# Query products of the second tile: from the first level of the inverse to levels 2 to 5

## What was changed

The counts of query products at five places change. In `small_products`, of the seven products around the transposes, two rather than one stand in front of the first group's transposes and five rather than six in front of the second group's. In the second tile's level 1, two stand in front of group 0 and none in front of group 1, where there were five and five. In its levels 2 to 5, three stand at the start of each, where there were two in levels 2 and 4 and none in levels 3 and 5. After the second tile's second `chunk_inputs` stand seven rather than six, so one less is left for the end. The total of 96 and their order stay.

```diff
                     if n >= 2:
                         g = n - 2
-                        q_columns(6 if n == 3 else 1)
+                        q_columns(5 if n == 3 else 2)
                         pe.wait_ge(S("mats_read"), 8 * t + 4 * g + 4)
...
                 for g in range(2):
                     if l == 1:
-                        q_columns(5 if t else 3)
-                    if t and l in (2, 4) and g == 0:
-                        q_columns(2)
+                        q_columns((2, 0)[g] if t else 3)
+                    if t and l > 1 and g == 0:
+                        q_columns(3)
                     pe.wait_ge(S("mlev_ready"), (LEVELS - 1) * 2 * t + 2 * (l - 1) + g + 1)
...
             for step, count in ((lambda: chunk_inputs(1, 0), 5), (lambda: chunk_state(1, 0), 8),
-                                (lambda: chunk_inputs(1, 1), 6), (lambda: tile_outputs(1), 0)):
+                                (lambda: chunk_inputs(1, 1), 7), (lambda: tile_outputs(1), 0)):
```

## The computation

```python
z_rwkv = token_shift(proj[..., :RWKV_COLS], rwkv_mu[i])
qkv = proj[..., RWKV_COLS:RWKV_COLS + ATTN_COLS]
y_a = rwkv7_time_mix(z_rwkv, ...)
...
def wkv7_scan(r, decay, k, v, kk, a):
    def step(state, inp):
        r_t, w_t, k_t, v_t, kk_t, a_t = inp
        sa = jnp.einsum('bhij,bhj->bhi', state, -kk_t)
        state = (state * w_t[:, :, None, :]
                 + sa[..., :, None] * (kk_t * a_t)[:, :, None, :]
                 + v_t[..., :, None] * k_t[:, :, None, :])
        y = jnp.einsum('bhij,bhj->bhi', state, r_t)
        return state, y
...
y_b = dilated_mixture_attention(qkv, slopes)
```

## Where the time went without the edit

| | |
|---|---|
| median of 3 runs | 659.88 us (658.7 to 660.28) |
| profiled execution, its own time | 661.48 us |
| its span | 659.7 us |
| PE busy | 599.8 us (91%), 4082 matmuls |
| DVE busy | 268.8 us (41%) |
| ACT busy | 225.7 us (34%) |
| POOL busy | 103.3 us (16%) |
| mean granted TensorE clock | 0.978 of full speed |

### One profiled run, no edit

The page is one execution under the profiler, slowest core; times in us unless marked ns, Lnnn a source line. Parts: engine busy times, 40 slices in busy tenths (PEclk is TensorE's granted clock), DMA queues, the critical chain, the costliest instruction groups (busy, mean ns, idle before and its releaser), DMA issues.

```text
span 659.7 us, 9853 instructions
## 1 busy us (share of the span) xinstructions
PE 599.8 (91%) x4082; PEld 454.9 (69%) x4082; DVE 268.8 (41%) x434; ACT 225.7 (34%) x342; POOL 103.3 (16%) x81
## 2 busy tenths in 40 slices
PE   6999999899999999999999999899999997776895
PEld 4887789688888999988889887544434432322374
DVE  4259862633433643368652464511111111010273
ACT  2522324123303444445556743420212201110474
POOL 1000061241304200015447810000000000000000
PEclk9999999999999999999999999789999998998898
DMA  8533110010032857745351989989999999999901
GB/s 314 219 113 143 65 64 2 9 56 1 1 119 77 316 192 291 257 190 208 113 192 65 370 347 374 385 322 421 421 422 423 421 422 421 422 422 420 406 5 64
DMA packets 23076, 156.57 MB, mean 237 GB/s; under 512 B 2688, under 2 KB 2816, under 8 KB 4608
## 3 DMA queue, kind: packets, MB, share of 16 engines
q1 hardware_dynamic: 23040, 156.06, 60.1%
HBM read 155.00 MB, written 1.05 MB: 237 GB/s over the span
## 4 chain that ended last, share of the span: by engine, by line
PE 62%; SPq 16%; DVE 9%; DMA 5%; POOL 3%; issue 2%; ACT 2%; DVEq 0%; ACTq 0%
SPq L412 10%; PE ps L523 7%; SPq L420 5%; PE ps L590 5%; PE ps L776 5%; PE ps L785 5%; PE ps L819 5%; DMA mem_high<-wd 4%; PE ps L505 4%; PE ps L905 3%; PE ps L965 3%; PE ps L1039 3%; PE ps L656 3%; PE ps L672 2%; PE ps L942 2%
## 5 line engine op out<-in xcount | busy, mean ns | idle before, releaser
L1052 ACT ACTIVATE mem_low<-ps 128x512 f32<-128x512 f32 (+1 forms) x94 | 52.4, 587 | 149.6 <-PE ps L656 39.1
L1386 POOL TENSOR_TENSOR part<-mem_low,part 128x512 fp32r<-128x512 f32 x40 | 56.0, 1400 | 135.9 <-ACT part L1052 133.5
L965 PE MATMUL ps<-mem_low,mem_high 128*32 128x512 f32 x512 | 63.5, 622 | 10.0 <-DMA mem_low<-wgu 9.3
L819 PE MATMUL ps<-part 128*128 128x256 f32 x384 | 50.6, 287 | 0.8 <-ACT mem_high L1052 0.8
L819 PEld LDWEIGHTS ps<-part 128*128 128x128 f32 x384 | 47.3, 191 | 1.1 <-issue 1.0
L590 PE MATMUL ps<-mem_high,mem_low 128*128 128x256 f32 x192 | 45.8, 385 | 1.9 <-DVE mem_low L1505 1.9
L1052 ACT ACTIVATE mem_high<-ps 128x512 f32<-128x512 f32 (+2 forms) x41 | 21.0, 512 | 77.2 <-PE ps L994 34.5
L942 PEld LDWEIGHTS ps<-mem_high 128*128 128x128 f32 x264 | 32.7, 198 | 21.1 <-issue 21.1
L1379 POOL TENSOR_TENSOR mem_low<-mem_low,mem_high 128x512 f32<-128x512 f32 x20 | 27.2, 1379 | 121.9 <-ACT mem_low L1052 109.7
L1052 ACT ACTIVATE part<-mem_low 128x2048 fp32r<-128x2048 f32 x22 | 41.9, 1906 | 12.8 <-DMA mem_low<-stream 12.8
L965 PEld LDWEIGHTS ps<-mem_low,mem_high 128*32 128x32 f32 x512 | 14.2, 111 | 44.5 <-issue 31.9
(11 more groups left out here) (260 smaller groups left out, 936.4 us busy)
## 6 DMA issues: line engine op xcount, KB each, us to landing
mem_low<-wgu SPq DMA_DIRECT2D x64, 1024.0 KB, 23.1
mem_low<-stream SPq DMA_DIRECT2D x41, 1024.0 KB, 4.9
mem_high<-wd SPq DMA_DIRECT2D x16, 1024.0 KB, 25.5
mem_low<-wd SPq DMA_DIRECT2D x16, 1024.0 KB, 21.4
mem_low<-wpg SPq DMA_DIRECT2D x4, 1024.0 KB, 25.9
mem_high<-crw SPq DMA_DIRECT2D x1, 1280.0 KB, 15.7
mem_low<-xT SPq DMA_DIRECT2D x4, 256.0 KB, 4.1
mem_low<-xtok SPq DMA_DIRECT2D x1, 1024.0 KB, 5.2
```

The lines of the kernel that those rows point to most:

```text
L819: m = mm(ps[:, 6, c * T:(c + 1) * T], w_parts[part_slot(n)][wp][:, k, c * P:(c + 1) * P], hT_parts[hp][:, k], start=k + p == 0, stop=k == ...
L965: m = mm(ps[e * SLOTS:(e + 1) * SLOTS, 6], hg[:, k, e * SLOTS:(e + 1) * SLOTS], gu_w[q][j][e // 2][:, e % 2, k % 2], start=k == 0, stop=k ...
L1052: return A(o, i, ACT.Copy, scale=scale)
L1386: ins = Pg.tensor_tensor(low[:, cs], whole[:, cs], high[:, cs].bitcast(F32), ALU.subtract)
```

## A guess before measuring

TensorE was taken as the bound, nearly always busy from 133 us on. Level 1's 1.5 us and 1.6 us at levels 3 and 5 summed to about 3.1 us saved, giving 656.7 us, range 655.0 to 659.3.

## Measured

The edit hardly moved the run time (-0.39%).

The changed kernel took 656.78 us (median of 7 runs, 656.19 to 658.0) against 659.25 us (658.01 to 660.28) of the kernel before beside it: a ratio of 0.9961, 95% interval 0.9948 to 0.9975, so 2.6 us less (1.6 to 3.4). That is faster by 0.39% (0.25 to 0.52), 0.5 us short of the forecast gain of 3.1 us.

A forecast was written before the change was run, and what follows sets the result against it.

The forecast's parts named there:

- the two gains that were added up: Second tile's inverse: level 1's wait for X avoided, net 1.4 to 1.6 us; waits at levels 3 and 5 filled, 1.6.
- Level 1 was to give 1.4 to 1.6 us: Second tile's level 1: the third product's 1.89 us wait for X avoided, less some 0.5 us new idle time.
- the wait for GpSimd's mlev: Level 1, group 1's T1 products: wait for mlev until about 131.4 us, some 0.5 us of new idle time.
- Levels 3 and 5 were to give 1.6 us: Second tile's inverse: three products (1.3 us) in front fill TensorE's 0.8 us wait for VectorE's sum at each level.
- The move around the transposes was to be neutral: Small products, both tiles: moving a product ahead of the transposes changes nothing, since VectorE is behind there.
- A product was priced at 0.43 us wherever it stands: Query products on TensorE: one product (two records) costs about 0.43 us anywhere; their total stays, so no work is saved.
- The gain was to pass to the end: Key projection directly follows the query products on the chain, so the whole gain, about 3.1 us, should reach the end.
- The danger named, the key unit's low part coming late: Second key unit's low part or transfers come late, expert loads hold the end: about 660.5 us; within 0.3%: 0.22.

## Review

### Why the prediction was right about the gain and wrong about where it came from

The change was forecast to save 3.1 us (656.7 us, range 655.0 to 659.3); it saved 2.6 us (656.78 us, ratio 0.9961, interval 0.9948 to 0.9975). That the time came within 0.1 us of the forecast is luck: the kernel before took 659.25 us beside the changed one, 0.6 us less than the 659.88 us that the forecast started from, and of the two gains that were added up one came out over 1 us too large and the other 0.4 us too small. The main cause of the measured gain is that TensorE's two waits for VectorE's sum, at levels 3 and 5 of the second tile's inverse, are filled with query products that used to stand at level 1. Of 2.29 us saved in the trace in one stretch (S, from the second tile's first small product to the first product behind level 5), 2.03 us came from levels 2 to 5. With three products put at each of those levels and level 1 left as it was, the kernel took 658.31 us beside 659.35 us of the kernel before, a ratio of 0.9972 (0.9957 to 0.9986), and with level 1 changed alone (its eight products at levels 2 and 4) 659.05 us beside 659.89 us, not clear of none (0.9970 to 1.0001). The times by themselves leave the share of level 1 wide open, up to 2.0 us; that it is the small one is read from the traces.

- **Level 1 was to give 1.4 to 1.6 us; in the trace it gave 0.26 us.** This is the step that failed. The prediction saw that the third product there opens a bank that waits 1.89 us for VectorE's X, and that the new order avoids it. It also saw the wait for GpSimd's mlev: 0.5 us forecast, 0.36 us listed, and 0.53 us by the starts (group 1's T1 products, L656, came 1.42 us behind group 0's, where eight of them take 0.89 us). It then looked only at the data of the next D products (X ready at about the time they start) and concluded that no more would be lost. But `chunk_inputs(0, 0)`, the products with the recurrence's first state (L703), stands in front of them in TensorE's program, and it waits for a signal that the first state may be read. That state has been zero since the start, but VectorE's program posts the signal behind the whole of its work on the second tile's small matrices. Before, TensorE came too late to notice (the signal at 133.5 us, the products at 137.29); now it idled 1.20 us. With the signal posted earlier in the changed kernel that idle time was gone, the first part of the stretch was 1.31 us shorter, and the kernel took 655.58 us beside 659.89 us.
- **Levels 3 and 5 were to give 1.6 us; they gave 2.03 us.** The mechanism was right and the size too small. The wait was read as the 0.78 us that the timeline of the kernel before lists, but from the start of the D products to the start of the next T1 products TensorE took 2.83 us before (145.79 to 148.62), and 1.89 us to what now follows (141.93 to 143.82): 0.94 us at each of the two levels, of which the listed wait is a part. The T1 products behind the wait also took 0.97 us to the next instruction instead of 0.89, which makes up the rest. The listed wait is 0.16 us too short because it counts from the listed end of the D products, 2.05 us behind their start, where what follows them without a wait starts after 1.89 us. So the starts of two instructions tell more than the idle time listed between them. The Trainium skill (Perfetto Trace Analysis, "Tensor Engine Instruction (MATMUL, LD_WEIGHTS)") says that TensorE's end time in a profile is a model, made from the instruction's size, and not a measurement. The 2.05 against 1.89 us fit that, though neighbouring products that overlap would show the same.
- **The move around the transposes was to be neutral, and was.** With that move and the one product in the tail alone the kernel took 660.06 us beside 659.89 us (ratio 0.9997, 0.9981 to 1.0013), and the stretch 54.78 us instead of 54.77.
- **A product was priced at 0.43 us wherever it stands.** That held: with all eight moved products put where TensorE had no wait, levels 2 to 5 grew from 35.28 to 38.74 us, by 3.46 us or 8 x 0.433.
- **The gain was to pass to the end.** It did. The danger named, the key unit's low part coming late, showed as a wait in the chain (GpSimd's last part ends at 215.86 us, the key products go on at 215.91), and cost 0.20 us: TensorE was 3.62 us ahead of the kernel before at the first key product and 3.42 us at the value projection and at the start of the attention. Of that lead 2.29 us are the stretch's; 0.58 us were there ahead of it, and 0.75 us came behind it, where the kernel before had a granted clock of 0.51 from 180 to 183 us.

Not settled: the version that puts the two products of levels 2 and 4 at levels 3 and 5 saved 1.16 us in that stretch, with no wait left at levels 3 and 5, but its time was 659.73 and 658.86 us, at 0.9995 and 0.9993 of before in two sets of runs (0.9981 to 1.0009 and 0.9980 to 1.0007). A gain of 1.16 us is just inside each interval, and why it did not show is open. It is the one result that speaks against the main cause.

### What to carry to other kernels

Filler work belongs where an engine waits, and only there: the same eight products cost 3.46 us at levels without a wait, and moving them paid, in the traces, almost only at the two levels that had idle time. Before a wait is counted as saved, follow the engine's own program to each next wait, and for each semaphore find the place in the other engine's program that posts it; a signal that guards nothing but old data should be posted as early as it is true. Where the profile shows idle time that waits for nothing ("issue"), such a signal by itself is a candidate: ask the trace for the program lines of the wait and of the signal, and moving the signal is a cheap test.

### What the runs showed of the hardware

A wait that shows as "issue" can still be a wait for another engine. The profile gave no releaser for the 1.20 us in front of `chunk_inputs(0, 0)` (L703), though posting VectorE's signal earlier, which took them away, showed them to be a wait for it. That signal is an increment by itself, carried by no computing instruction, and neither the timeline nor the list of waits has a row for it. Under their program lines the trace of the changed kernel has both ends (duration in ns as least, median and most; first and last start in us):

```profile
L1517 DVEq EVENT_SEMAPHORE  x1: 50/50/50, 132.9 to 132.9; - x1
L701 PEldq EVENT_SEMAPHORE  x1: 2282/2282/2282, 130.7 to 130.7; - x1
```

VectorE's signal is recorded at 132.9 us, and TensorE's wait lasts 2.28 us, to about 133.0. In the kernel before, the signal is at 133.5 us and the wait, at 134.2 us, lasts 0.05 us; with the signal posted earlier it is at 111.7 us, and the wait, at 129.9 us, again lasts 0.05 us.

TensorE can fall to a lower granted clock behind a wait of 1.89 us, with one of 0.90 us some 3 us ahead of it. The part of S with that wait was profiled in five executions (the kernel before and four versions that leave level 1 alone): in two, the mean granted clock was 0.62 and 0.63 from 131 to 134 us and 0.81 and 0.80 from 134 to 137 us, and the part took 1.64 and 1.66 us longer; in three it stayed at 1.00. In the three executions of kernels without that wait (the changed kernel, level 1 changed alone, the signal posted earlier) it stayed at 1.00, which are too few to show that the wait is the cause. Of the two levels, 1.2 and 2.4 GHz, a mean between is a stretch that has some of each. So taking the wait away may save more on average than the 2.29 us of S; five executions do not settle how much.

VectorE is slowed by GpSimd only in some of its instructions. Here VectorE makes Z (L1488, L1490) and X (L1504, L1505) of the second tile. Its timeline in the changed kernel, around GpSimd's operation at 124.37 us (1.48 us long):

```profile
123.83 0.88 DVE L1488 TENSOR_TENSOR mem_low<-mem_high 128x256 f32<-128x256 f32 x2
124.75 1.64 DVE L1490 TENSOR_TENSOR mem_low<-mem_low,mem_high 128x512 f32<-128x512 f32 x1
126.42 1.42 DVE L1498 TENSOR_TENSOR mem_low<-ps,mem_high 128x512 f32<-128x512 f32 x2
127.87 0.89 DVE L1488 TENSOR_TENSOR mem_low<-mem_low,mem_high 128x256 f32<-128x256 f32 x2
128.79 0.69 DVE L1490 TENSOR_TENSOR mem_low<-mem_low,mem_high 128x512 f32<-128x512 f32 x1
129.52 0.69 DVE L1504 TENSOR_TENSOR mem_low<-ps,mem_high 128x512 f32<-128x512 f32 x1
130.24 0.92 DVE L1505 TENSOR_TENSOR mem_low<-mem_low,mem_high 128x512 f32<-128x512 f32 x1
```

And before, where GpSimd began at 124.52 us:

```profile
124.41 1.83 DVE L1488 TENSOR_TENSOR mem_low<-mem_high 128x256 f32<-128x256 f32 x2
126.28 0.69 DVE L1490 TENSOR_TENSOR mem_low<-mem_low,mem_high 128x512 f32<-128x512 f32 x1
```

L1490 takes 0.69 us alone and 1.64 where it begins behind GpSimd's start; L1488's pair takes 0.89 alone, 0.88 where both had begun before GpSimd, and 1.83 where the second began behind GpSimd's start. The loss is 0.95 us either way: the product that now stands ahead of the transposes put GpSimd's start 0.43 us later in S (6.13 us behind its start instead of 5.70), and with it moved the victim, and saved nothing. L1504, of the same shape as L1505 but with one input from PSUM, kept 0.69 us beside GpSimd's run of operations from 129.35 us, where L1505 took 0.92. No row has L1505 alone; L1490, an addition of the same size with both inputs in SBUF, takes 0.69 us alone. The Trainium skill (SBUF — State Buffer, "Who interferes with whom") states this rule: a VectorE instruction with two inputs in SBUF contends with a GpSimd instruction that reads SBUF, and one with at most one such input, outside the modes that use both ports, does not. The trace agrees, with 1.64 and 0.92 us for the first kind and 0.69 us for the second.
